# Keys and values of the own tokens and two chunks swept first, the weights read a second time

### What is the reference?

```python
h = rmsnorm(x, mix_norm_w); proj = h @ w_in          # q, k, v, g of 512 columns each, then a, b of the convolution
y_ret = retention_group(q, k, v, g, ...)             # both directions, chunks of 128 tokens, state = sum of decayed k v^T
y_conv = conformer_conv_group(a, b, ...)             # u = a*sigmoid(b), 31 taps per channel, layernorm, silu
x = x + concat(y_ret, y_conv) @ w_out
x = x + memory_cross_attention(rmsnorm(x), rmsnorm(mem), w_xq, w_xkv, w_xo)
x = x + square(relu(rmsnorm(x) @ w_ff1)) @ w_ff2
return rmsnorm(x, final_norm_w)
```

### Which lines change?

Keys and values of the two own chunks and of the first two other chunks are now computed first, with eight PSUM banks, in one sweep over the eight KV tiles (now called KV0). Queries, gates and the convolution's halves follow, and then the same weights are read again (8 more tiles, 136 in all) for the 12 chunks that are left. The states of the two early chunks are multiplied within the convolution's products. VectorE does a first block of 18 taps ahead of the first chunk of the second sweep, and the transposes and low parts of queries and own keys all come behind that chunk. Three smaller edits: the last addition to x2 is split by row tiles, so that transposes of the first can go ahead of the second; the very last output piece is cut into two of 256 columns, the last of them accumulated in another bank and added by VectorE in two steps; one of the last stores is issued by ScalarE.

```diff
-QG, AB, KV, XK, WO, XV_A, XQ, XV_B, XO, MLP = 0, 8, 16, 24, 32, 40, 44, 52, 56, 64
-N_TILES = 128
+KV0, QG, AB, KV, XK, WO, XV_A, XQ, XV_B, XO, MLP = 0, 8, 16, 24, 32, 40, 48, 52, 60, 64, 72
+N_TILES = 136
...
-        CONV_TAPS_UNTIL = 6
-        LAST_PIECES = ((0, 0, 512), (0, 512, 1024), (1, 0, 512), (1, 512, 1024))
+        CONV_TAPS_UNTIL = 7
+        LAST_PIECES = ((0, 0, 512), (0, 512, 1024), (1, 0, 512), (1, 512, 768), (1, 768, 1024))
...
+            def opening_keys_values():
+                banks = ((4, 5), (6, 7), (0, 1), (2, 3))
...
+                for k in range(1, KT - 2):
+                    pe.wait_ge(w_hi, HI_COUNT[KV0 + k + 1])
+                    for n in (2, 3, 0, 1):
...
+                        for x in (high, low):
+                            for c in range(2):
+                                product(k, n, c, x, whi)
+                    lo_ready(KV0 + k)
+                    for n in range(4):
+                        for c in range(2):
+                            ins = product(k, n, c, high, wlo)
+                    ins.then_inc(w_used, 1)
...
+            opening_keys_values()
+            pe.wait_ge(rope_t, 6)
+            pe.wait_ge(v_ev, 2)
+            for k in range(KT):
+                tokens_by_columns(QG + k, [k], (4, 6, 5, 7), own_hi, own_lo, 2, k == 0, k == KT - 1)
...
+                    if p == 0 and j == 2:
+                        chunk_state(0)
+                        chunk_state(1)
...
+            def chunk_state(r):
...
+                    pe.wait_ge(rope_out, r + 5)
+                    pe.wait_ge(v_ev, r + 3)
+                    if r < 4:
+                        pe.wait_ge(qk_lo, 4)
...
-            own_keys_values()
-            turn_queries_keys(0, 1)
-            for r in range(RC):
+            for r in range(2, RC):
                 keys_values(r + 2)
-                if r == 0:
-                    turn_queries_keys(2, 3)
-                if r:
+                if r == 2:
+                    turn_queries_keys(0, 1, 2, 3)
+                if r >= 3:
                     chunk_state(r - 1)
...
             for t in range(TT):
+                rope(4 + t, q_rot[:, t, :], own_cs[:, 0, t, :], own_cs[:, 1, t, :])
+                split_low(*((28, 29), (30, 31))[t])
+            split_low(32, 33)
...
-            turned_qk_low(0, 1)
-            taps_done = 0
+            taps_done = more_taps(0, 18)
...
+                weighted_values(r, 2 * (j % 2) + 1)
+                if r == 2:
+                    turned_qk_low(0, 1, 2, 3)
...
             add_rows(XO_BANK, x2, [0])
+            dve.wait_ge(xo_half, 2)
+            add_rows(XO_BANK, x2, [1], [0])
             dve.wait_ge(w_used, XO + 8)
-            add_rows(XO_BANK, x2, [1])
+            add_rows(XO_BANK, x2, [1], [1])
```

More of the change, by code:

```diff
@@ L325, in _ @@
             sp.dma_start(edge_rows, d["x_edge"]).then_inc(edge_in, 16)
-            for i in range(AB + 2, KV + 2):
-                load_tile(i)
-            load_chunk(0)
+            load_tile(QG)
+            load_tile(QG + 1)
             sp.wait_ge(own_sq, TT + 1)
             load_rows(0)
-            for i in range(KV + 2, XK):
+            load_tile(QG + 2)
+            load_tile(QG + 3)
+            load_rows(1)
+            for i in range(QG + 4, KV + 2):
                 load_tile(i)
-            load_chunk(1)
-            load_tile(XK)
-            load_tile(XK + 1)
-            for r in range(RC):
-                if r >= 2:
+            load_chunk(2)
+            load_chunk(3)
+            load_rows(2)
+            for i in range(KV + 2, XK + 2):
+                load_tile(i)
+            for r in range(2, RC):
+                if r >= 4:
                     load_chunk(r)
-                if r:
+                if r >= 3:
                     load_rows(r)
@@ L357, in _ @@
                 load_tile(i)
[L358 to L362, removed]
+            for t, c, ready in ((0, 0, x3_act), (0, 1, x3_dve), (1, 1, x3_dve)):
+                sp.wait_ge(ready, t + 1)
+                cut = slice(*LAST_CUT[t][c])
+                sp.dma_start(out[t * P:(t + 1) * P, cut], final[:, t, cut]).then_inc(stored, 16)
             sp.wait_ge(stored, 16 * 2 * TT)
@@ L395, in rope_add @@
                 pool.tensor_tensor(dst, rt[0], rt[1], ALU.add).then_inc(rope_out, 1)
+            for r in range(2):
+                rope_add(r, k_rot[r])
             for t in range(TT):
[L398 to L403, removed]
+                rope_add(2 + t, k_own[:, t, :])
+            chunk_low(2)
+            chunk_low(3)
+            for t in range(TT):
+                rope_add(4 + t, q_rot[:, t, :])
             def sum_channels(src, n):
@@ L407, in sum_channels @@
                 pool.tensor_tensor(conv_sq[:, 0, :], conv_sq[:, 0, :], conv_sq[:, 1, :], ALU.add).then_inc(c_add, 1)
[L409 to L413, removed]
+            for r in range(2, RC):
+                pool.wait_ge(kvp_mm, r - 1)
                 rope_add(4 + r, k_rot[r % 2])
-                if r == 0:
+                if r == 2:
                     pool.wait_ge(q_copy, 2)
@@ L531, in _, with high, low, product @@
[L531 to L538, removed]
+            def opening_keys_values():
+                banks = ((4, 5), (6, 7), (0, 1), (2, 3))
+                def high(k, n):
+                    return two_hi[:, k, P * n:P * (n + 1)] if n < 2 else own_hi(k, n - 2)
+                def low(k, n):
+                    return two_lo[:, k, P * n:P * (n + 1)] if n < 2 else own_lo(k, n - 2)
+                def product(k, n, c, x, w, last=False):
+                    return mm(ps[:, banks[n][c], :], x(k, n), w[:, (KV0 + k) % SLOTS, 512 * c:512 * c + 512],
+                              start=(k == 0 and x is high and w is whi), stop=last)
+                for c in range(2):
+                    pe.wait_ge(w_hi, c + 1)
+                    product(0, 2, c, high, whi)
+                    product(0, 3, c, high, whi)
+                    pe.wait_ge(xth_l, 1)
+                    product(0, 2, c, low, whi)
+                    product(0, 3, c, low, whi)
+                    pe.wait_ge(two_l, 1)
+                    for n in range(2):
+                        product(0, n, c, high, whi)
+                        product(0, n, c, low, whi)
+                for c in range(2):
+                    pe.wait_ge(w_lo, c + 1)
+                    for n in range(4):
+                        ins = product(0, n, c, high, wlo)
+                ins.then_inc(w_used, 1)
+                for k in range(1, KT - 2):
+                    pe.wait_ge(w_hi, HI_COUNT[KV0 + k + 1])
+                    for n in (2, 3, 0, 1):
+                        if n == 2:
+                            pe.wait_ge(xth_l, k + 1)
+                        if n == 0:
+                            pe.wait_ge(two_l, k + 1)
+                        for x in (high, low):
+                            for c in range(2):
+                                product(k, n, c, x, whi)
+                    lo_ready(KV0 + k)
+                    for n in range(4):
+                        for c in range(2):
+                            ins = product(k, n, c, high, wlo)
+                    ins.then_inc(w_used, 1)
+                pe.wait_ge(w_hi, HI_COUNT[KV0 + KT])
+                lo_ready(KV0 + KT - 1)
+                pe.wait_ge(xth_l, KT)
+                pe.wait_ge(two_l, KT)
+                for n in range(4):
+                    for k in range(KT - 2, KT):
+                        for x in (high, low):
+                            for c in range(2):
+                                product(k, n, c, x, whi)
+                        for c in range(2):
+                            ins = product(k, n, c, high, wlo, k == KT - 1)
+                        if n == 3:
+                            ins.then_inc(w_used, 1)
+                        elif k == KT - 1:
+                            ins.then_inc(kv_mm, 1)
@@ L550, in turn_rms @@
                 ins.then_inc(row_mm, 1)
+            def chunk_state(r):
+                bank = STATE_BANK[r % 2 if r < 2 else 2 + r % 2]
+                if r < 2:
+                    pe.wait_ge(rope_out, r + 1)
+                    pe.wait_ge(v_ev, r + 1)
+                    pe.wait_ge(q_ev, TT)
+                    pe.wait_ge(g_ev, 1)
+                else:
+                    pe.wait_ge(rope_out, r + 5)
+                    pe.wait_ge(v_ev, r + 3)
+                    if r < 4:
+                        pe.wait_ge(qk_lo, 4)
+                    else:
+                        pe.wait_ge(s_upd, 2 * (r - 1))
+                for h in range(HEADS):
+                    cut = slice(HD * h, HD * (h + 1))
+                    ins = pe.matmul(ps[:, bank, cut], k_rot[r % 2][:, cut], v_w[r % 2][:, cut], start=True, stop=True)
+                ins.then_inc(kvp_mm, 1)
             for p in range(2):
-                if p == 1:
+                if p == 0:
+                    pe.wait_ge(rope_t, 12)
+                    pe.wait_ge(v_ev, 4)
```

(131 more changed lines are left out.)

370 lines of the change are left out of this document (181 added, 189 removed).

### What did one profiled run look like?

One profiled execution on the slowest core, in us unless ns is written; L12 is line 12 of the kernel. 1 busy time (PEld: TensorE's weight loads), 2 busy tenths in 40 slices (PEclk: granted clock), 3 DMA queues, 4 the chain that ended last, 5 costly groups with the idle time before them and its releaser, 6 DMA issues.

```text
span 581.2 us, 8208 instructions; the slowest of 8 cores (580.5 to 581.2 us)
## 1 busy us (share of the span) xinstructions
PE 573.1 (99%) x3304; PEld 500.7 (86%) x3304; DVE 412.1 (71%) x616; ACT 267.5 (46%) x412; POOL 221.2 (38%) x120
## 2 busy tenths in 40 slices
PE   9999999999999999999999999999999999999995
PEld 8799888888888888899988998889998988988974
DVE  3979848999999533755963777546786595695673
ACT  4788644111122212735352865445647156165253
POOL 3400055322224433249581033200753462471553
PEclk9999999999999999999999999999999999999998
DMA  8998302222432243495285543455666666666501
GB/s 231 329 339 258 103 1 72 73 73 74 109 108 73 74 145 99 136 266 188 81 284 179 180 147 117 138 151 175 184 186 191 187 191 186 181 187 189 168 1 72
DMA packets 25716, 89.03 MB, mean 153 GB/s; under 512 B 2864, under 2 KB 4144, under 8 KB 25552
## 3 DMA queue, kind: packets, MB, share of 16 engines
q1 hardware_dynamic: 25680, 88.52, 49.7%
HBM read 87.46 MB, written 1.05 MB: 152 GB/s over the span
## 4 chain that ended last, share of the span: by engine, by line
PE 95%; DVE 2%; DMA 1%; POOL 0%; issue 0%; SPq 0%; POOLq 0%; ACT 0%; DVEq 0%
PE ps L606 18%; PE ps L477 18%; PE ps L484 9%; PE ps L608 9%; PE ps L883 5%; PE ps L890 5%; PE ps L884 5%; PE ps L497 4%; PE ps L503 4%; PE ps L498 4%; PE ps L575 3%; PE ps L625 2%; PE ps L827 2%; PE ps L579 1%; DMA wraw<-in_tiles 1%; DVE wraw_r L1204 1%
## 5 line engine op out<-in xcount | busy, mean ns | idle before, releaser
L441 POOL TENSOR_TENSOR wraw_r<-wraw,whi 128x1024 fp32r<-128x1024 f32 x48 | 127.3, 2671 | 163.1 <-ACT whi L929 163.1
L606 PE MATMUL ps<-whi,chunk_reg_r 128*128 128x512 f32 x448 | 123.8, 398 | 0.0
L606 PEld LDWEIGHTS ps<-whi,chunk_reg_r 128*128 128x128 f32 x448 | 83.1, 188 | 19.4
L1204 DVE SCALAR_TENSOR_TENSOR wraw_r<-wraw,table,whi 128x512 fp32r<-128x512 f32 x80 | 91.9, 1214 | 4.8 <-ACT whi L929 4.7
L608 PE MATMUL ps<-wraw_r,chunk_reg_r 128*128 128x512 f32 x224 | 70.4, 395 | 0.0
L929 ACT ACTIVATE whi<-wraw 128x1024 fp32r<-128x1024 f32 x64 | 65.2, 1054 | 9.6 <-DMA wraw<-in_tiles 9.6
L989 ACT ACTIVATE chunk_reg_r<-chunk_reg 128x1024 fp32r<-128x1024 f32 x14 | 14.8, 1058 | 106.8 <-DMA chunk_reg<-in_xt_rest 106.8
L884 PE MATMUL ps<-rope_reg_r,whi 128*128 128x256 f32 x256 | 62.1, 281 | 0.0
L883 PE MATMUL ps<-rope_reg_r,whi 128*128 128x256 f32 x256 | 62.0, 281 | 0.0
L395 POOL TENSOR_TENSOR rope_reg<-rope_reg 128x512 f32<-128x512 f32 x16 | 20.7, 1295 | 98.8 <-DVE rope_reg L1330 98.8
L477 PE MATMUL ps<-whi,chunk_reg_r 128*128 128x512 f32 x224 | 56.8, 395 | 0.0
(11 more groups left out here) (273 smaller groups left out, 1110.2 us busy)
## 6 DMA issues: line engine op xcount, KB each, us to landing
wraw<-in_tiles SPq DMA_DIRECT2D x127, 512.0 KB, 4.6
chunk_reg<-in_xt_rest SPq DMA_DIRECT2D x14, 512.0 KB, 5.3
rope_reg<-in_x_rest SPq DMA_DIRECT2D x14, 512.0 KB, 6.1
res<-in_x_own SPq DMA_DIRECT2D x2, 512.0 KB, 14.7
own_reg<-in_mem_t SPq DMA_DIRECT2D x1, 1024.0 KB, 8.8
rope_reg<-in_mem SPq DMA_DIRECT2D x2, 512.0 KB, 3.4
own_reg<-in_xt_halo SPq DMA_DIRECT2D x7, 144.0 KB, 8.9
wraw<-in_tiles SPq DMA_DIRECT2D x2, 256.0 KB, 4.9
```

Source lines behind the costliest of these rows:

```text
L441: pool.tensor_tensor(wlo[:, s, :], wraw[:, s, :], whi[:, s, :], ALU.subtract).then_inc(w_lo_pool, 1)
L606: mm(ps[:, pair + c, :], x, whi[:, s, 512 * c:512 * c + 512], start=(k == 0 and opening), stop=False)
L1204: dve.scalar_tensor_tensor(out=wlo[:, s, cut], in0=wraw[:, s, cut], scalar=norm_col(c), in1=whi[:, s, cut], op0=ALU.mult, op1=ALU.subtract ...
```

### How fast was the old version?

| | before |
|---|---|
| median of 3 runs | 583.37 us (583.33 to 583.42) |
| the profiled execution | 583.02 us |
| its span, slowest core | 581.2 us (cores 580.5 to 581.2) |
| TensorE busy | 573.1 us (99%) |
| VectorE busy | 412.1 us (71%) |
| ScalarE / GpSimd busy | 267.5 / 221.2 us |
| DMA | 89.03 MB, mean 153 GB/s |
| TensorE's share of the chain that ended last | 95% |

### Faster or slower?

New time over old: 1.0234, so slower.

The changed kernel is slower: 597.19 us (median, 596.3 to 597.65) against 583.39 us for the kernel before on the same chip, a ratio of 1.0234 (95% interval 1.0221 to 1.0246), some 13.8 us.

A forecast was written before the change was run, and what follows sets the result against it. TensorE was taken to bound the kernel; 0.8 us gained from its waits and 0.8 at the end make 1.6, less 0.5 for a new wait: net 1.1 us gained, 582.3 us, range 580.9 to 585.2.

The forecast's parts named there:

- its own way to slower: Early in the kernel: stretched VectorE operations make TensorE wait, 4 us lost against 1.6 us gained, 585.8 us; slower 0.20.
- TensorE is the limit, so only its waits and the two ends can be won: Whole kernel: same matmuls, the added 8 tiles fall on engines not the limit; 1.6 us to win together.
- The opening's low part: Kernel's opening: TensorE lost 0.3 us to a low part, and this was expected to go.
- the 0.5 us at x2: Rows of x2: they cost TensorE 0.5 us, and this was expected to go.
- The end gains 0.8 us from shorter pieces: Kernel's end: GpSimd's 1.30 us product halves over 256 columns, VectorE's and ScalarE's steps shorten: about 0.8 us gained.
- One new wait of about 1 us, at the state of chunk 2: After the convolution: VectorE needs some 25 us, TensorE arrives after about 24; wait about 1 us, counted as 0.5.
- The sum of VectorE's work: After the convolution's products: 17.6 us of low parts and taps plus about 7.5 us of other work, some 25 us.
- Later VectorE's work per chunk fits under TensorE's: Chunks after chunk 2's state: VectorE's work per chunk fits under TensorE's 12.1 us, so no further wait was counted.
- VectorE's operations stretch while GpSimd works, so the first block of taps runs 5 us late: First block of taps: 5 us late, so TensorE waits there and again at the following states.
- The rotations ahead of the queries: Early chunks' rotations before the queries: a possible TensorE wait, an alternative within the 4 us lost on the slower way.

### Why was the prediction wrong?

It forecast 582.3 us, a range of 580.9 to 585.2, and slower with a chance of 0.20; the range ended below its own way to slower, 585.8 us. Measured were 597.2 us.

**The main cause: VectorE comes too late at two places where TensorE had never waited before.** First, the early chunks' rotations and weighted values now stand ahead of the queries, and the row norms ahead of both: TensorE idles up to 6.2 us, and then runs at half clock, which costs 2.5 us more on the slowest core. With those norms left out, and two low parts of weights moved behind the rotations, the kernel took 592.27 us, 1.0140 of the kernel before instead of 1.0234. Second, the block of 18 taps ahead of the second sweep starts VectorE, and GpSimd behind it, late into that sweep: with 16 taps left out, so that no block stands there, it took 592.44 us, 1.0154. With both left out it took 586.15 us, 1.0043.

**"TensorE is the limit, so only its waits and the two ends can be won": the gains held, the reason failed.** The opening's low part no longer holds TensorE up, and the 0.5 us at x2 became 0.2 us. From the memory keys to the last matmul's start 0.2 us was gained. But an engine that is not the limit on average can still come last at one place, and VectorE did at two.

**"The end gains 0.8 us from shorter pieces": held.** From the last matmul's start to the span's end it was 6.5 us before (574.72 to 581.2) and 5.75 after (589.25 to 595.0): 0.7 us. Which of the edits at the end gave it was not tested.

**"One new wait of about 1 us, at the state of chunk 2": failed, in place and in size.** The sum of VectorE's work was right, some 25 us forecast and 25.8 measured (113.13 to 138.96 us), and TensorE found the last of those low parts ready at 139.50 us, having itself stood 1.7 us on the way. But the sum looked at the last consumer alone. Low parts of weights were needed on the way (the 1.7 us, in three waits), and GpSimd needs VectorE's rotation of chunk 2 before it can go on to its products and then to chunk 4's low part (2.9 us). When the block of taps ahead of that rotation was left out, the rotation came 6.9 us earlier, counted from the start of the sweep, and this wait was gone, with GpSimd's program unchanged.

**"Later VectorE's work per chunk fits under TensorE's": failed.** VectorE's rotations stand 12.73 us apart, TensorE needs 12.1 per chunk. They stood 12.74 us apart in the kernel before too (161.30 to 174.04), without a wait: there a rotation began 4.5 us behind the end of its chunk's products (148.58 after 144.08) and 6.5 us three chunks later (186.86 after 180.36), a delay that grew by some 0.6 us per chunk and for which there was room. After the change it began 7 to 12 us behind them. The slower pace alone cost little, 0.4 us of named wait; the late start cost the 2.9 us ahead of chunk 4. The profile before shows VectorE 71% busy, an average that hid this.

**"VectorE's operations stretch while GpSimd works, so the first block of taps runs 5 us late": in part.** The block itself was not stretched (18 taps in 6.9 us, GpSimd idle); four low parts of weights ahead of it were, to 7.0 us where four at 1.22 us make 4.9.

**The rotations ahead of the queries: not in the sum at all, named only as a way to slower, with 4 us for all of it. This is the step that cost most.** They were the largest part, 6.2 us of wait and 2.5 us of clock on the slowest core. The rotation's 1.4 us of VectorE was never the matter. What had to be followed was its inputs: own rows at 36.7 us, their squares, three table loads of 1.28 us, squares of chunk 0 at 49.1 us, one row buffer, rows of chunk 1 at 55.6 us; and then the weighted values, which take the norm and whose bank the queries need. All of this ran before the change too, with nobody behind it who waited. A core whose own rows landed 5 us earlier showed no such wait and ended 8 us sooner in the same run.

**What remains open** is 0.43%, 2.5 us, with 1.7 us of waits for low parts of weights still in it, and why about 1 us of the second sweep went with the block of taps though no row of the waits names it. The run without the block also does 16 taps less, so how much is the block's place and how much its work is not known. Also open is whether both places can be mended with the whole computation kept: one other order of the low parts gave nothing (599.35 us alone, and 592.42 against 592.27 us with the norms left out), and a second row buffer for the early chunks, with two low parts moved, gave 3.1 thousandths (595.97 us).

### What carries over to other kernels?

Where an order of work is changed, follow each consumer that moved forward back through every input to its DMA, across engines: the cost here lay in squares, tables and one buffer that no row of the waits before had shown. An engine at 71% can still be slower per stage than the bottleneck, and live off a head start; compare the two paces within the stage, and ask who begins it ahead. Count a wait of TensorE's with the stretch behind it, since the same matmuls may then run at half clock and count as busy.

### What was not expected of the hardware?

- The same idle stretch was followed by a low clock on some cores and not on others. Behind 6.2 us of idle time core 7's TensorE ran at 0.50 (eight matmuls 3.75 us, otherwise 1.87). Behind the wait of 2.9 to 3.0 us ahead of chunk 4, which all eight cores had, the clock fell on cores 2 to 5 (core 3's was 0.68 over the next 5 us) and stayed at 1.00 on the four others.
- VectorE and GpSimd slow each other in both directions: 18 taps took 12.13 us beside GpSimd and 7.79 without it; two low parts on VectorE took 5.61 us beside two on GpSimd that took 7.52. The Trainium skill, "SBUF — State Buffer", in its section on the two separate sides, states that the two engines share a pair of ports under an exclusive lock, held for a whole instruction, when VectorE's operation has two SBUF inputs and GpSimd's reads SBUF. The direction agrees with the trace; the amount was 4.3 us on the taps, beside GpSimd work that lasted 5.9 us of that block.
- In the first 36 us the loads moved 242 GB/s against 294 before, at a DMA share of 0.88 against 0.94; the two chunks' tiles come in pieces of 128 KB, and packets under 2 KB rose from 1,596 to 2,665. That the smaller packets are the reason was not tested.
- The own rows' landing differed by 5 us between cores of one run (31.7 to 36.7 us), and the one core that had them early ended 5 us or more ahead of all others (587.0 us against 592.3 to 595.0).
